# Gates and mixing in weight units of 512 columns by half of the inner dimension, in a two-layer mixer and expert kernel

### What does this kernel compute?

```
proj = rmsnorm(h, norm_mix) @ w_in                  # gq gk gv gr glr hq hf_f hf_b hv hr
y_gla = head_norm(bidir_gla(...)) * silu(gr)        # heads 0-3, 512 columns
y_hg  = head_norm(bidir_gla(...)) * silu(hr)        # heads 4-7, 512 columns
h = h + concat([y_gla, y_hg]) @ w_out               # the mixing, 1024 x 1024
v = rmsnorm(h, norm_ffn)
h = h + (swiglu(v) in layer 0, top-2 of 8 experts in layer 1)
gate = sigmoid(rmsnorm(h, norm_ple) @ w_ple_gate)
h = h + (p @ w_ple_proj) * gate
```

### Which lines change?

The gate and output weights are loaded as units of 4 blocks of the inner dimension by 512 columns. gr and hr are computed by token block, one bank each. The silu of hr is taken straight from its two banks. Heads 0 to 3 are gated, transposed and entered into the mixing as two half-sums, before heads 4 to 7 are gated; the last two units complete the sums. h is added to by token block and column half; the last transposes come after the first quarter of the dense gate, or, in layer 1, after one of the four small products of the layer's embedding. The dense stage opens its down banks with a starting matmul instead of four matmuls on zeros; its first gate and up products run by halves of the inner dimension.

```diff
+YT_BANK, MIX_BANK, TURNED_BANK = (0, 1, 5, 6), (4, 7, 0, 1), (2, 3, 0, 1)
...
-                    return col_view(w_out[u[1]])[:, :, u[2] * FG:(u[2] + 1) * FG]
+                    half, c = divmod(u[2], 2)
+                    return col_view(w_out[u[1]])[:, 4 * half:4 * half + 4, c * 512:(c + 1) * 512]
...
+            def outputs_turned(L, *blocks):
+                for b in blocks:
+                    pe.wait_ge(y_ready, 4 * L + b + 1)
+                    transposes(psum[YT_BANK[b]], lambda kk, t: SR[:, t, (2 * b + kk) * P:(2 * b + kk + 1) * P])
...
+                def gates(part, inner, t):
+                    bank = psum[PROJ_BANK[part, t]] if inner else free(PROJ_BANK[part, t], (part, t, L))
+                    w = split(U0[("in", L, part, inner)])
+                    w = [W[:, w, i, :].rearrange("p (k n) -> p k n", k=4) for i in range(2)]
+                    for k in range(4):
+                        last = three(bank[:, :], parts((XH, XL), ALL, 4 * inner + k, slice(t * P, (t + 1) * P)),
+                                     parts(w, ALL, k), inner == 0 and k == 0, inner == 1 and k == 3)
                    if inner:
                        last.then_inc(filled, 1)
...
-                half_of_tokens("hr", 1, 0)
+                gates("hr", 1, 0)
                 weighted(28)
                 scores(30, 31)
+                gates("hr", 1, 1)
+                outputs_turned(L, 0, 1)
                 weighted(29, 30, 31)
-                half_of_tokens("hr", 1, 1)
 
             def mix_out(L):
-                for b in range(4):
-                    if b == 0:
-                        data(pe, ("hr", 0, L))
-                    if b == 3:
-                        data(pe, ("hr", 1, L))
-                        turn_over(7, 6)
-                    pe.wait_ge(y_ready, 3 * L + max(b, 1))
-                    transposes(psum[4 + b], lambda kk, t: SR[:, t, (2 * b + kk) * P:(2 * b + kk + 1) * P])
-                turn_over(3, 9)
-                for n in range(4):
-                    tokens(psum[n], cols(split(U0[("out", L, n)])), (XH, XL),
-                           arrival=("yT", L) if n == 0 else None).then_inc(filled, 1)
-                    if n:
-                        data(pe, ("mix", L, n - 1))
-                        turn_h(n - 1, 4 + n - 1)
+
+                def mixed(n, tokens_of, arrival=False):
+                    half, c = divmod(n, 2)
+                    w = split(U0[("out", L, n)])
+                    w = [W[:, w, i, :].rearrange("p (k n) -> p k n", k=4) for i in range(2)]
+                    where = [(k, t) for k in range(4) for t in tokens_of] if arrival else \
+                        [(k, t) for t in tokens_of for k in range(4)]
+                    for k, t in where:
+                        if arrival and t == 0 and k % 2 == 0:
+                            data(pe, ("yT", L, 2 * half + k // 2))
+                        last = three(psum[MIX_BANK[2 * c + t]][:, :],
+                                     parts((XH, XL), ALL, 4 * half + k, slice(t * P, (t + 1) * P)), parts(w, ALL, k),
+                                     half == 0 and k == 0, half == 1 and k == 3)
+                        if k == 3 and (half or (c, t) in ((0, 1), (1, 1))):
+                            last.then_inc(filled, 1)
+
+                data(pe, ("hr", 0, L))
+                data(pe, ("hr", 1, L))
+                mixed(0, (0, 1), arrival=True)
+                outputs_turned(L, 2, 3)
+                mixed(1, (0, 1))
+                mixed(2, (0, 1), arrival=True)
+                mixed(3, (0,))
+                data(pe, ("mix", L, 1))
+                turn_h(0, TURNED_BANK[0])
+                turn_h(1, TURNED_BANK[1])
+                mixed(3, (1,))
+                if L:
+                    embed(0)
+                    h_turned_last(L)
+
+            def h_turned_last(L):
                 data(pe, ("mix", L, 3))
-                turn_h(3, 7)
+                turn_h(2, TURNED_BANK[2])
+                turn_h(3, TURNED_BANK[3])
...
+                def first_gate_up():
+
+                    w = {}
+                    for which, inner in ((0, 0), (1, 0), (0, 1), (1, 1)):
+                        if not inner:
+                            w[which] = cols(split(first + which))
+                        for k in range(4 * inner, 4 * inner + 4):
+                            if k % 2 == 0:
+                                data(pe, ("normT", 1, k // 2))
+                            for c in range(2):
+                                last = three(psum[4 + which][:, c * T:(c + 1) * T],
+                                             parts(w[which], ALL, k, slice(c * P, (c + 1) * P)),
+                                             [UH[:, k, :], UL[:, k, :]], k == 0 and c == 0, k == KD - 1)
+                        if inner:
+                            last.then_inc(gu_full[which], 1)
+                        if (which, inner) == (0, 0):
+                            h_turned_last(0)
+                        if (which, inner) == (0, 1):
                             spread_roots(1, 6)
...
-                embed(0)
...
+            def squares_by_tokens(r, L):
+
+                fn(WARM[:, 1:2], WARM[:, 0:1], ACT.Sqrt)
+                for t in range(NT):
+                    act.wait_ge(h_piece, H_PIECE["mix", L, 2 + t])
+                    fn(hn[:, t, FIRST_PART[r]:D], h[:, t, FIRST_PART[r]:D], ACT.Square,
+                       accum_out=STAT[:, 1, r, t:t + 1]).then_inc(squares, 1)
...
                 head_squares(L, 2, 3)
-                unit("hr", 0)
                 act.wait_ge(omean, 2 * L + 1)
                 fn(HST[:, 2, 0:12], HST[:, 1, 0:12], ACT.Sqrt).then_inc(oroot, 1)
+                fn(WARM[:, 1:2], WARM[:, 0:1], ACT.Silu)
+                unit("hr", 0)
+                for t in range(NT):
+                    bank = take(("hr", t, L), PROJ_BANK["hr", t])
+                    fn(SR[:, t, 512:D], bank[:, :], ACT.Silu, scale=STAT[:, 2, 3 * L, t:t + 1]).then_inc(emptied["a"], 1)
+                turned = lambda b: scaled_high(("yT", L), b, YT_BANK[b], lambda k: (C_GON if k < 4 else C_HON) + L)
+                turned(0)
+                turned(1)
                 head_squares(L, 3, 5)
                 act.wait_ge(omean, 2 * L + 2)
                 fn(HST[:, 2, 12:16], HST[:, 1, 12:16], ACT.Sqrt).then_inc(oroot, 1)
-                fn(WARM[:, 1:2], WARM[:, 0:1], ACT.Silu)
-                bank = take(("hr", 1, L), PROJ_BANK["hr", 1])
-                for t in range(NT):
-                    last = fn(SR[:, t, 768:D], bank[:, t * FG:(t + 1) * FG], ACT.Silu, scale=STAT[:, 2, 3 * L, t:t + 1])
-                last.then_inc(emptied["a"], 1)
-                for b in range(4):
-                    scaled_high(("yT", L), b, 4 + b, lambda k: (C_GON if k < 4 else C_HON) + L)
                 unit("hr", 1)
-                norm = lambda b: scaled_high(("normT", 3 * L + 1), b, 4 + b, lambda k: C_FFN + KD * L + k, UH)
+                turned(2)
                 follow(("out", L, 0))
+                turned(3)
+                norm = lambda b: scaled_high(("normT", 3 * L + 1), b, TURNED_BANK[b], lambda k: C_FFN + KD * L + k, UH)
                 follow(("out", L, 1))
+                follow(("out", L, 2))
+                norm_first(3 * L + 1)
                 norm(0)
-                follow(("out", L, 2))
                 norm(1)
-                norm_first(3 * L + 1)
+                squares_by_tokens(3 * L + 1, L)
+                root(3 * L + 1)
+                if L == 0:
+                    follow(("out", L, 3))
                 norm(2)
                 norm(3)
-                norm_last(3 * L + 1)
-                if L == 0:
-                    follow(("out", L, 3))
 
...
-                masks(30, 31)
                 dve.wait_ge(gates_ready, L + 1)
                 dve.wait_ge(oroot, 2 * L + 1)
                 link(nc.vector.reciprocal(HST[:, 3, 0:12], HST[:, 2, 0:12]))
-                gated(0)
+                gated(0).then_inc(y_ready, 1)
+                masks(30, 31)
                 gated(1).then_inc(y_ready, 1)
+                low(base + 18)
+                turned = lambda b: scaled_low(("yT", L), b, YT_BANK[b], lambda k: (C_GON if k < 4 else C_HON) + L)
+                turned(0)
+                turned(1)
+                data(dve, ("hr", 1, L))
                 gated(2).then_inc(y_ready, 1)
                 head_means(12, 16)
-                low(base + 18)
                 dve.wait_ge(oroot, 2 * L + 2)
                 link(nc.vector.reciprocal(HST[:, 3, 12:16], HST[:, 2, 12:16]))
-                data(dve, ("hr", 1, L))
                 gated(3).then_inc(y_ready, 1)
-                for b in range(4):
-                    scaled_low(("yT", L), b, 4 + b, lambda k: (C_GON if k < 4 else C_HON) + L)
                 low(base + 19)
-                norm = lambda b: scaled_low(("normT", 3 * L + 1), b, 4 + b, lambda k: C_FFN + KD * L + k, (UH, UL))
+                turned(2)
+                turned(3)
```

(114 more changed lines are left out.)

### Where does the old version spend its time?

The page is one execution under the profiler, slowest core; times in us unless marked ns, Lnnn a source line. Parts: engine busy times, 40 slices in busy tenths (PEclk is TensorE's granted clock), DMA queues, the critical chain, the costliest instruction groups (busy, mean ns, idle before and its releaser), DMA issues.

```text
span 1648.0 us, 24716 instructions
## 1 busy us (share of the span) xinstructions
PE 1604.0 (97%) x9207; PEld 1403.8 (85%) x9207; DVE 1356.0 (82%) x1257; ACT 1156.7 (70%) x1300; POOL 178.4 (11%) x172
## 2 busy tenths in 40 slices
PE   7999999999999999999999999999999999999997
PEld 7999999999998887788888888888888888888876
DVE  6999555556789967989989989989988988988985
ACT  6887543335788756777777777777777777777766
POOL 0768000000067600000000000000000000000000
PEclk9999999999999999999999999999999999999999
DMA  8323665552432447999999999999999999999980
GB/s 270 103 78 119 214 201 182 180 193 69 149 103 81 172 158 261 368 353 371 359 354 371 360 341 379 356 347 379 353 347 381 353 343 374 363 346 380 354 296 26
DMA packets 181206, 444.62 MB, mean 270 GB/s; under 512 B 10124, under 2 KB 82584, under 8 KB 181144
## 3 DMA queue, kind: packets, MB, share of 16 engines
q1 hardware_dynamic: 180848, 443.67, 75.7%
q10 hardware_dynamic: 296, 0.10, 0.0%
HBM read 442.70 MB, written 1.05 MB: 269 GB/s over the span
## 4 chain that ended last, share of the span: by engine, by line
PE 84%; DVE 9%; ACT 4%; issue 2%; POOL 1%; DMA 0%; DVEq 0%; SPq 0%; ACTq 0%; POOLq 0%
PE bank L570 26%; PE bank L572 25%; PE bank L571 25%; DVE W L1662 2%; PE bank L700 2%; PE bank L896 1%; DVE ring L1759 1%; PE bank L881 1%; DVE hn L1841 1%; ACT W L1082 1%; PE bank L717 1%; POOL ring L1610 1%; DMA ring<-in_w_in_dram 0%; DVE G L1733 0%; PE bank L889 0%
## 5 line engine op out<-in xcount | busy, mean ns | idle before, releaser
L1662 DVE TENSOR_TENSOR W<-ring,W 128x2048 fp32r<-128x2048 f32 (+1 forms) x421 | 965.7, 2297 | 181.0 <-ACT W L1082 179.0
L1082 ACT ACTIVATE W<-ring 128x2048 fp32r<-128x2048 f32 (+1 forms) x421 | 804.4, 1912 | 338.3 <-PE bank L572 335.0
L570 PE MATMUL bank<-W,VH 128*128 128x512 f32 x896 | 352.4, 393 | 3.1 <-DVE VL L2153 2.0
L572 PE MATMUL bank<-W,VL 128*128 128x512 f32 x896 | 349.9, 390 | 0.0
L571 PE MATMUL bank<-W,VH 128*128 128x512 f32 x896 | 349.5, 390 | 0.0
L570 PE MATMUL bank<-W,HH 128*128 128x512 f32 x536 | 210.4, 393 | 0.9 <-DVE HL L2158 0.9
L572 PE MATMUL bank<-W,HL 128*128 128x512 f32 x536 | 208.8, 389 | 0.0
L571 PE MATMUL bank<-W,HH 128*128 128x512 f32 x536 | 208.7, 389 | 0.0
L570 PEld LDWEIGHTS bank<-W,VH 128*128 128x128 f32 x896 | 168.7, 188 | 38.7 <-DVE VL L2153 2.2
L572 PEld LDWEIGHTS bank<-W,VL 128*128 128x128 f32 x896 | 168.6, 188 | 35.5
L571 PEld LDWEIGHTS bank<-W,VH 128*128 128x128 f32 x896 | 168.6, 188 | 34.1
(11 more groups left out here) (295 smaller groups left out, 2287.1 us busy)
## 6 DMA issues: line engine op xcount, KB each, us to landing
ring<-in_w_exp_gate_dram SPq DMA_DIRECT2D x112, 1024.0 KB, 5.9
ring<-in_w_exp_up_dram SPq DMA_DIRECT2D x112, 1024.0 KB, 5.3
ring<-in_w_exp_down_dram SPq DMA_DIRECT2D x112, 1024.0 KB, 5.4
ring<-in_w_in_dram SPq DMA_DIRECT2D x32, 1024.0 KB, 5.7
ring<-in_w_dense_gate_dram SPq DMA_DIRECT2D x11, 1024.0 KB, 5.3
ring<-in_w_dense_up_dram SPq DMA_DIRECT2D x11, 1024.0 KB, 5.4
ring<-in_w_dense_down_dram SPq DMA_DIRECT2D x11, 1024.0 KB, 5.0
ring<-in_w_out_dram SPq DMA_DIRECT2D x8, 1024.0 KB, 5.1
```

The lines of the kernel that those rows point to most:

```text
L570: mm(out, left[0], right[0], start=start, stop=False, skip_group_check=True)
L572: return mm(out, left[1], right[0], start=False, stop=stop, skip_group_check=True)
L1082: fn(W[:, n % SPLIT_RING, 0, at], ring[:, slot_of(n), at], ACT.Copy).then_inc(high_ready, 1)
L1662: tt(W[:, s, 1, at], ring[:, slot_of(n), at], W[:, s, 0, at].bitcast(F32), ALU.subtract).then_inc(split_ready, 1)
```

### What were the times without the change?

| | |
|---|---|
| median of 3 runs | 1645.87 us (1645.45 to 1645.88) |
| the profiled execution | 1650.1 us, its span 1648.0 us |
| TensorE busy | 1604.0 us (97%) |
| VectorE busy | 1356.0 us (82%) |
| ScalarE busy | 1156.7 us (70%) |
| granted TensorE clock | 0.992 |
| mixing, layer 0 | about 165.8 to 197.2 us from the span's start |
| mixing, layer 1 | about 572 to 603.4 us |
| expert jobs | from about 626 us to near the end |

### What happened to the run time?

Faster: a run takes 0.71% less time than it did.

| | before | after |
|---|---|---|
| median | 1645.45 us (5 runs, 1643.84 to 1645.88) | 1634.55 us (5 runs, 1631.38 to 1636.57) |
| the profiled execution | 1650.1 us, span 1648.0 us | 1631.54 us, span 1629.4 us |
| granted TensorE clock in it | 0.992 | 0.997 |
| TensorE busy | 1604.0 us | 1585.7 us |
| VectorE busy | 1356.0 us | 1356.0 us |

The ratio after to before is 0.9929, 95% interval 0.9914 to 0.9944: 0.0071 x 1645.45 = 11.7 us, 9.2 to 14.2.

The account below looks back on a forecast made before the run. TensorE was taken to bound the mixing, entered through a chain with a hole. Layer 0's 6 us and layer 1's 2.5 us make 8.5 us, giving 1637.4 us, range 1634.2 to 1641.8.

Parts of the forecast that it names:

- the last one, layer 1: Layer 1, same hole but followed by routing through VectorE: 2.5 us gained.
- The main cause: Way into the mixing: heads 0 to 3 gated early fill the hole, first mixing matmul 4.3 us earlier.
- Layer 0: Layer 0 as a whole: 4.3 - 1 + 2 + 0.7 = 6 us gained, kept by the TensorE-bound dense stage.
- Half of the head transposes: Mixing: eight of sixteen head transposes move inside it and cost about 1 us.
- Wider matmuls: Wider matmuls may give up to 1 us; 0.7 entered in layer 0's sum.
- At the end: End of layer 0's mixing: add, transpose and four matmuls on zeros leave the path, 2 of 2.5 us gained.
- a weight split and an embedding product: Layer 1's routing: both now stand ahead of the last norms, about 2.3 us lost.
- the early root's return: Layer 1's routing: the root comes earlier, returning part of the 1.60 us wait before the logits' transpose.
- The rival that did not come: Gates' two banks, taken late on ScalarE, hold hr's matmuls and scan's end over 6 us per layer: 1649.5 us; slower 0.04.

Follow-up runs that it names:

- both profiled runs: The changed kernel's main profiled execution (1631.54 us) and its repeat with no edit, whose median was 1635.35 us, ratio 0.9929.
- a second profile of the old code: The kernel before the change, with 17 matmuls on zeros added in layer 1's routing: 1644.48 us, ratio 0.9986.

### Why was the prediction too small?

The forecast was 1637.4 us, a gain of 8.5 us, with a range down to 1634.2. Measured were 1634.55 us and, by the ratio, a gain of 11.7 us, which from the 1645.87 us of the forecast is 1634.18, a shade below that end: the direction was right and the size too small. The step that was off is the last one, layer 1.

**The main cause was named rightly and is shown.** Most of the gain is the hole between scan and mixing, in which TensorE ran transposes and fifteen matmuls on zeros. Counted from the last scores, the first mixing matmul starts 4.35 us earlier than before in layer 0 and 4.31 us earlier in layer 1 (577.76 and 562.89 us from the span's start), 8.7 us of the 11.5 that the rewritten stages give. With the heads 4 to 7 transposed ahead of the first half-sum again, and all else as changed, the kernel took 0.9993 of the time before (interval 0.9983 to 1.0002): the gain was gone. Against the changed kernel that order costs 4.7 us in each layer, but about 1.5 of them are matmuls at the lower clock behind the empty hole, which the kernel before avoided with its zeros.

**Layer 0 was sized well: 6 us forecast, 6.2 measured.** The forecast had the mixing begin 4.3 us earlier than 171.85 us, where the last matmul on zeros is listed as ending. The first mixing matmul had started at 171.50; after the change it starts at 165.78, 5.72 us earlier, of which 1.37 were there before the change acts, so 4.35. Half of the head transposes moved inside the mixing for about 1 us; by the distance to the next matmul they take 0.79 (171.33 to 172.12). Wider matmuls were to give up to 1 us, taken as 0.7. They did: the 192 mixing matmuls of 256 columns stand 0.12 us apart and make 23.0 us, the 96 of 512 columns 0.228 us apart and make 21.9, so 1.1 us. With the transposes moved in, the mixing takes 23.68 us instead of 24.08. At the end 2 of 2.5 us were taken as gained; 1.44 came. The eight transposes of h that now follow the first quarter of the gate take 0.79 us of the 2.5; the last 0.3 was not traced.

**The step that failed is layer 1.** It was to give 2.5 us, and gave 5.3 us up to the rank matmul (4.71 in the mixing, 0.60 behind it). By layer 0's terms the forecast had 4.3 - 1 + 0.7 = 4.0 us for the mixing, so 1.5 us lost in the routing behind it, where 0.60 was gained. Two terms make that up.

The forecast charged 2.3 us there for a weight split and an embedding product put ahead of the last norms. The norms end 1.35 us later behind the mixing than before the change (4.73 us against 3.38), and not even that is the two pieces' alone. Moved behind the norms and the logits, they gave back 0.15 us only: VectorE waited 1.95 us for ScalarE instead, which had its squares, root and high parts to do. With the root moved behind the norms and the two pieces left ahead of them, the norms ended at 4.74 us, no sooner. Either the pieces or the root hold the norms, side by side, and both together cost 1.35 us; the charge was the split's own length, as if nothing ran beside it.

The second term is the early root's return. Before the change a table load of 1.28 us, the squares and the root came behind the norms, the logits were held for them, and another load followed. From the end of the norms to the rank matmul were 7.00 us before and are 5.05 now, 1.95 less. With the root put back behind the norms the rank matmul came 3.7 us later, of which one extra table load of that trial is 1.3, so 2.4; the kernel took 2.75 us longer by the medians, with intervals that overlap. The forecast had the root's return as part of 1.60 us; it is 2.0 to 2.4.

The Trainium skill, "ScalarE: Activation LUTs", section "What ACT_TABLE_LOAD costs", states about 1283 ns for the load, which the trace's 1.28 us bears out, and a drain of about 1380 ns with it; in the run with the late root the load began 0.02 us after the activation before it ended, and the next activation started 1.30 us after the load began (595.05 and 596.35), so no such drain was paid.

**What the prediction left out is the clock.** In the profiled run before the change the granted clock in the routing is 0.82, and the eight gather matmuls are 0.43 us apart; after it, in both profiled runs, 1.00 and 0.23 us. Matmuls on zeros put into the waits of the old routing brought the clock there to 1.00, shortened the stretch from 18.9 to 16.3 us, and the kernel by 2.3 us. So 2.7 us of the difference of the two traces is this, and the other 4.4 us beyond the 11.5 (1.4 ahead of the mixing, 3.0 in layer 1's scan) come and go between executions of one kernel: a second profile of the old code has none of them. How much of the 2.7 the timed runs hold is open: 11.5 us of rewritten stages already make up the timed 11.7 within its interval, and the 2.3 us have an interval of 0.2 to 4.4. From the rank matmul to the gathered rows were 9.5 us in the old kernel, whose TensorE had idled 1.60 us ahead of the logits' transpose, and 9.3 us with the late root, behind 3.44 us idle. They were 6.8 us in both profiles of the changed kernel, behind 0.57 us idle, and in the old one with zeros. That the clock depends on what TensorE did just before agrees with the Trainium skill, "TensorE: Matmul & The Clock Gate", section "What's actually happening", which has it set by how busy the engine has been recently.

**The rival that did not come.** The forecast's way to a slower kernel was that the gates' banks, taken late on ScalarE, would hold the scan's end. In layer 0 the last scores start 27.15 us after the scores at 131.40 us, and started 26.96 us after the same scores before the change (132.96), so 0.2 us was lost.

Not tried alone: the wider units, the second gate's silu from its banks, and the later transposes at the start of the dense stage; their parts are read from the traces only.

### What carries over to other kernels?

Where a reduction waits for its last inputs, look whether it can be entered by halves of its inner dimension: the half that is ready fills the wait of the other, so that TensorE neither falls to the lower clock in a wait nor spends the time on zeros. Charge a piece put into a chain of two engines with what it adds beyond the other engine's work, not with its length; and where two pieces hold the same point side by side, taking one away gives nothing back. And before moving a square root or an exponential, follow the function tables of ScalarE: an early root in the table already loaded can free the path of two pieces behind it.

### What did the runs show of the hardware?

After 2.3 and 1.2 us of idle TensorE with eight transposes between, in the kernel with all heads first, the first eight matmuls of 512 columns ran 0.42 us apart, at the lower of the two levels (1.2 GHz), and the later ones 0.23 apart, at the higher: the granted clock was 0.53 from 173.4 to 176.8 us and 0.97 from there to 180 us. In the old kernel, with fifteen matmuls on zeros at the same place, the granted clock was 1.00 from 165.6 to 171.9 us and to 180 us behind it. The clock also differs between executions of the same code: in layer 1's scan the old kernel had 0.86 over 24 us in one profile and 1.00 in another, and took 179.4 and 176.5 us for it.

Matmuls of 256 columns were 0.12 us apart and those of 512 columns 0.228. The Trainium skill, "TensorE: Matmul & The Clock Gate", section "Back-to-back issue gap", gives N / 2.4 + 2.5 ns for an isolated matmul, by estimate 109 and 216 ns, and about 131 ns for N=512 in a sustained stream; this case's float32r stream is slower than both, and by about 11 ns more for each matmul than the first, so that half as many matmuls of twice the width save 1.1 us in 23.
